# Streaming encoder step on 8 cores: attention scores as pairs of chunks in the two halves of the array, with other buffers for the keys

## The chip, the cores and the metric

The kernel is one program that runs on all 8 NeuronCores of one Trainium2 chip, with other data on each. A core has TensorE for matrix products (PE in the rows; its weight loads are PEld), VectorE (DVE), ScalarE (ACT), GpSimd (POOL), and SyncE (SP), which here issues nearly all DMA transfers. Each engine runs its own list of instructions in order, and engines wait for each other on semaphores. The metric is the time of one execution in microseconds of the slowest core. TensorE has a granted clock, which the profile gives as a share of 2.4 GHz; its two levels are 1.00 and 0.50.

## What is computed

One layer of an encoder: 2048 prompt rows and 64 sample rows with a past of 512, width 1024, 8 heads of 64. All data are float32. The part that the change touches:

```python
h = rms(x, g_pre_mix)
q, k, v, f, gate_b, gate_c, u = split(h @ w_in)
logf = log_sigmoid(f + b_f); c = cumsum(logf)          # per head
s = q @ k.T * HEAD_DIM ** -0.5 + (c_q - c_k)           # keys not after the query
o_attn = softmax(s) @ v
o_conv = gate_b * causal_conv3(gate_c * u)
x = x + rms(concat(rms(o_attn), rms(o_conv)) @ w_o)
x = x + rms(relu(rms(x) @ w_up) ** 2 @ w_down)
```

The prompt's and the sample's y, k, v, logf and the convolution's state are returned.

## The kernel before

Each core projects keys and values of all 2048 rows for itself, and owns 256 of the rows as queries (32 of each group of 256) and 8 sample rows. For near float32 precision every product is made of three: a tensor is split into a rounded part (`_hi`, by a copy on ScalarE to fp32r) and a rest (`_lo`, by a subtraction on VectorE), and TensorE adds hi.hi, hi.lo and lo.hi in PSUM.

The stages follow each other on TensorE:

1. *Key tiles* (`project`, L1241): 17 tiles of 128 rows, `t`, each 72 products (8 blocks `k` of the width, three passes, three column cuts). In the middle of tile t (after block 4, `TURN_AT`) `turn_keys(t - 1)` (L1253) transposes the finished keys of the tile before into the bank `TURN`. ScalarE runs for each t: `rows_first(t + 2)` (round the next but one `xt`, L599), `key_rows(t)` (L630 to L636), `square_rows(t + 1)` (L604), `key_turned_out(t - 1)` (L645, rounds the turned keys to `khi`). VectorE runs `rows_rest(t + 2)` (L899), `value_rows(t)` (L922 to L926), `row_scale(t + 1)`, `keys_rest(t - 1)` (L933, `klo`). SyncE loads `xn` (once the squares of the tile before are done), then `xt`, and stores `khi` and `klo` to scratch in HBM. A turn waits for the `klo` of the turn before.
2. *Input projection* (L1319): 16 weight tiles `i`: four for queries, then C, u and B of each block of the convolution. ScalarE rounds them (`in_first`, L669), VectorE makes the rest (`in_rest`, L982), three tiles ahead. `query_first` and `query_rest` (L701, L991) make `qz_hi`, with the head's queries in both halves of the 128 partitions, and `qz_lo`, with the rest in the head's own half and zeros in the other, which GpSimd writes. After tile 5 TensorE sums the forget logarithms (L1330 to L1338), VectorE adds the sums up (`forget_sums`, L1039 to L1044), TensorE turns them after tile 7 (L1341).
3. *Attention*: the scores of a head are six chunks of 128 queries by 512 keys, `CHUNKS` as (query tile, key chunk). A chunk (`score`) has the product `qz_hi` . `k_hl` (L1385), where `k_hl` holds the head's `khi` in its own half and `klo` in the other, so that one 128-deep product gives two of the three; the mask by an identity, in four of the six (L1387); and `qz_lo` . `k_hl` (L1388). Three banks hold chunks; VectorE takes each with the decay added and a maximum (L1097), ScalarE takes the exponent (`weigh`, L771). Then the head's weights are turned in eight steps (`turn_weights`, L1413) through three banks, ScalarE rounds each step (L778), VectorE makes its rest (L1106), and TensorE multiplies by the values (`value`, L1424). While head h is turned, the last two chunks of head h + 1 are made, one after step 1 and one after step 4; between the value products of head h the first four chunks of head h + 2.
4. *Output projection and the MLP* (L1471).

Keys go through three buffers of `k_hl`. Their loads (`load_keys`, L481 and L482) stand in SyncE's list: head 0 after tile 10 of the input projection, head 1 once the squares of the convolution are summed, head 2 once the convolution's part of `m` is split.

## Time and profile before

| | us |
|---|---|
| three runs, median | 611.78 (610.87 to 612.45) |
| the profiled execution | 611.75 |
| its span, slowest core (5) | 609.9 |
| spans of the cores | 603.3 to 609.9 |
| key tiles, to the last product of tile 16 | 218.6 |
| input projection, to the first score product | 287.65 |
| TensorE busy, share of the span | 95% |
| VectorE, ScalarE, GpSimd busy | 51%, 50%, 7% |

Rows come from core 5. A start is in us from the span's start; "x4" is a count of instructions; "[1.48 <-DVE xt_lo L899]" says that the engine was idle for 1.48 us and what ended that. An instruction's duration in a row holds its way through the engine, so products that follow each other at 0.23 us show 0.39 each; what TensorE can do in a time is read from the starts. Idle time in brackets with "issue" has no releaser in the profile.

### The profile page before, as it was taken

What the parts mean: (1) busy time and instruction counts of PE and PEld (TensorE: products, weight loads), DVE (VectorE), ACT (ScalarE), POOL (GpSimd) and SP (SyncE); (2) the same over time, 40 slices, a digit from 0 to 9 for tenths busy, and PEclk for the clock granted to TensorE, in tenths of its full rate; (3) what the DMA queues carried; (4) which work ended last, traced back from release to release, by engine and by line L of the source; (5) the groups of instructions that cost most, each with busy time, mean ns of one, the idle gap of its engine ahead of it and who ended that gap; (6) DMA issues with size and microseconds to landing.
All of it is one profiled execution on the core that took longest, in us unless ns stands there. A gap on an engine that the chain in (4) does not pass through costs nothing.

```text
span 609.9 us, 10168 instructions; the slowest of 8 cores (603.3 to 609.9 us)
## 1 busy us (share of the span) xinstructions
PE 576.8 (95%) x4064; PEld 552.1 (91%) x4064; DVE 311.3 (51%) x630; ACT 303.6 (50%) x536; POOL 43.4 (7%) x65
## 2 busy tenths in 40 slices
PE   6987999999999988999599997999999999999997
PEld 6987999999999988986478886999999999999996
DVE  3523632321321247852588887746876665443322
ACT  4634424423532459342466668754976663543411
POOL 0040000000000021110100000223000000000000
PEclk8987999999999999999799999999999999999999
DMA  8863555356355269433998704852575656456502
GB/s 232 275 172 103 130 181 191 117 168 217 113 141 162 61 182 295 172 82 112 227 233 237 195 35 143 303 180 70 179 236 178 186 186 206 145 172 219 163 1 71
DMA packets 43895, 101.72 MB, mean 167 GB/s; under 512 B 5700, under 2 KB 23268, under 8 KB 41544
## 3 DMA queue, kind: packets, MB, share of 16 engines
q1 hardware_dynamic: 42792, 99.61, 54.1%
q0 software_dynamic: 768, 1.18, 0.7%
q8 instruction: 32, 0.52, 0.4%
q10 hardware_dynamic: 288, 0.27, 0.1%
q14 instruction: 15, 0.12, 0.1%
HBM read 90.40 MB, written 10.65 MB: 166 GB/s over the span
## 4 chain that ended last, share of the span: by engine, by line
PE 77%; DVE 8%; ACT 7%; DMA 5%; issue 2%; SPq 0%; ACTq 0%; DVEq 0%
PE bank L1471 32%; PE bank L1241 29%; PE bank L1319 5%; DVE p_hl L1106 2%; PE bank L1424 1%; DMA k_hl<-klo_scratch 1%; PE bank L1253 1%; DMA xt_s<-xt 1%; DMA par_c<-par 1%; DMA in_raw<-wt 1%; PE bank L1385 1%; PE bank L1413 1%; PE bank L1388 1%; DVE w_lo L1114 1%; PE bank L1365 1%
## 5 line engine op out<-in xcount | busy, mean ns | idle before, releaser
L1114 DVE TENSOR_TENSOR w_lo<-raw,w_hi 128x1024 fp32r<-128x1024 f32 x68 | 83.3, 1238 | 49.6 <-ACT w_hi L766 49.4
L1241 PE MATMUL bank<-wkv_hi,xt_hi 128*128 128x384 f32 (+2 forms) x408 | 89.8, 329 | 5.9 <-DVE wkv_lo L903 4.4
L1241 PE MATMUL bank<-wkv_lo,xt_hi 128*128 128x384 f32 (+2 forms) x408 | 88.2, 325 | 0.0
L1241 PE MATMUL bank<-wkv_hi,xt_lo 128*128 128x384 f32 (+2 forms) x384 | 82.8, 325 | 0.0
L766 ACT ACTIVATE w_hi<-raw 128x1024 fp32r<-128x1024 f32 x68 | 71.0, 1056 | 17.3 <-PE bank L1471 16.1
L1241 PEld LDWEIGHTS bank<-wkv_hi,xt_hi 128*128 128x128 f32 x408 | 70.5, 193 | 6.4 <-DVE wkv_lo L903 4.6
L1241 PEld LDWEIGHTS bank<-wkv_lo,xt_hi 128*128 128x128 f32 x408 | 71.3, 193 | 0.0
L899 DVE TENSOR_TENSOR xt_lo<-xt_s,xt_hi 128x1024 fp32r<-128x1024 f32 x16 | 19.6, 1225 | 100.7 <-ACT xt_hi L599 100.6
L599 ACT ACTIVATE xt_hi<-xt_s 128x1024 fp32r<-128x1024 f32 (+1 forms) x17 | 17.6, 1037 | 106.1 <-PE bank L1241 95.2
L1241 PEld LDWEIGHTS bank<-wkv_hi,xt_lo 128*128 128x128 f32 x384 | 67.0, 193 | 0.0
L1471 PE MATMUL bank<-u_hi,w_hi 128*128 128x264 f32 x256 | 36.2, 284 | 0.5 <-DVE a_relu L1211 0.5
L1471 PE MATMUL bank<-u_hi,w_lo 128*128 128x264 f32 x256 | 36.2, 284 | 0.0
L1471 PE MATMUL bank<-u_lo,w_hi 128*128 128x264 f32 x256 | 36.1, 284 | 0.0
L1471 PEld LDWEIGHTS bank<-u_hi,w_hi 128*128 128x128 f32 x256 | 33.1, 188 | 0.7 <-DVE a_relu L1211 0.7
L1471 PEld LDWEIGHTS bank<-u_hi,w_lo 128*128 128x128 f32 x256 | 33.1, 188 | 0.0
L1471 PE MATMUL bank<-hm_hi,w_hi 128*128 128x264 f32 x224 | 31.9, 285 | 1.2 <-DVE w_lo L1114 1.2
L1471 PEld LDWEIGHTS bank<-u_lo,w_hi 128*128 128x128 f32 x256 | 33.0, 188 | 0.0
L1471 PE MATMUL bank<-hm_hi,w_lo 128*128 128x264 f32 x224 | 31.6, 284 | 0.0
L1471 PE MATMUL bank<-hm_lo,w_hi 128*128 128x264 f32 x224 | 31.6, 284 | 0.0
L778 ACT ACTIVATE p_hl<-bank 128x512 fp32r<-128x512 f32 (+3 forms) x64 | 25.6, 409 | 10.2 <-PE bank L1413 9.7
L586 POOL TENSOR_TENSOR sq_sum<-sq_sum,sq 128x264 f32<-128x264 f32 x12 | 11.9, 993 | 262.4 <-ACT sq L834 262.2
L1471 PEld LDWEIGHTS bank<-hm_hi,w_hi 128*128 128x128 f32 x224 | 28.9, 188 | 1.4 <-issue 1.4
(260 smaller groups left out, 1001.1 us busy)
## 6 DMA issues: line engine op xcount, KB each, us to landing
raw<-wt SPq DMA_DIRECT2D x68, 512.0 KB, 4.7
xt_s<-xt SPq DMA_DIRECT2D x16, 512.0 KB, 5.7
xn_s<-xn SPq DMA_DIRECT2D x16, 512.0 KB, 4.6
in_raw<-wt SPq DMA_DIRECT2D x16, 512.0 KB, 9.8
wkv_raw<-wkv SPq DMA_DIRECT2D x8, 516.0 KB, 12.6
khi_scratch<-khi SPq DMA_DIRECT2D x16, 256.0 KB, 6.0
klo_scratch<-klo SPq DMA_DIRECT2D x16, 256.0 KB, 6.2
k_hl<-khi_scratch SPq DMA_DIRECT2D x8, 512.0 KB, 7.4
```

The lines of the kernel that those rows point to most:

```text
L586: pool.tensor_tensor(total[:, :], total[:, :], part[:, j % 2, :], ALU.add).then_inc(sem(f"{parts}_added"), 1)
L599: act.activation(xt_hi[:, t % 2, :, 0:n], xt[:, t % X_SLOTS, :, 0:n], ACT.Copy).then_inc(sem("xt_hi_done"), 1)
L766: act.activation(w_hi[e % W_SLOTS][:, :, :], raw_tile(e)[:, :, :], ACT.Copy).then_inc(sem("w_hi_done"), 1)
L778: act.activation(p_valid(p_hi, j), bank_valid(T_BANK[n % 3], j), ACT.Copy).then_inc(sem("p_hi_done"), 1)
L899: dve.tensor_tensor(rest, xt[:, t % X_SLOTS, :, 0:n], xt_hi[:, t % 2, :, 0:n].bitcast(F32), ALU.subtract).then_inc(sem("xt_lo_done"), 1)
L1106: dve.tensor_tensor(p_valid(p_lo, j), bank_valid(T_BANK[n % 3], j), p_valid(p_hi, j).bitcast(F32), ALU.subtract).then_inc(sem("p_lo_done"), 1)
L1114: dve.tensor_tensor(w_lo[e % W_SLOTS][:, :, :], raw_tile(e)[:, :, :], w_hi[e % W_SLOTS][:, :, :].bitcast(F32), ALU.subtract).then_inc(sem( ...
L1241: mm = pe.matmul(b[c][:, 0:W_CUTS[c + 1] - W_CUTS[c]], x[:, t % X_SLOTS if x is xt_lo else t % 2, k, :], w[:, k, W_CUTS[c]:W_CUTS[c + 1]], ...
L1253: tr = pe.transpose(TURN[:, a * P:a * P + n], kn[0:n, a * P:(a + 1) * P], ident[0:n, 0:n])
L1319: mm = pe.matmul(b, w[:, k, :], x[:, k, :], start=(a == 0 and k == 0), stop=(a == 2 and k == KB - 1))
L1365: mm = pe.matmul(bank[5][0:SQ, :], p_s[0:n, c, :], vals_s[0:n, c, :], start=c == 0, stop=c == CB)
L1471: mm = pe.matmul(b, w[:, k, :], x[:, at + k, :], start=first and i == 0 and k == ks[0], stop=last and i == 2 and k == ks[-1])
```

## The change

The keys of a head are laid out anew: `k_hl` has the even chunks of 512 keys in the lower 64 partitions and the odd ones in the upper, for `khi` and for `klo` (`part`). Two chunks are made as a pair in two banks: first the mask for both, if there is one, then three passes, each with one 64-deep product in the lower half of the array and one in the upper. `qz_lo` gets the rest in both halves, so its zeros go. `CHUNKS` is reordered so that a pair has one query tile; the two late chunks come as one pair after step 1 of the transposes, the four early ones as pairs after value products 0 and 3. Heads 0 to 2 load their keys at other points. A weight tile of the input projection has a place of its own (`in_hi_first`), and rounding runs four tiles ahead. Tile 1's keys are turned at the end of tile 2. ScalarE and VectorE treat a tile's turned keys ahead of the next squares. `m` is split into two tensors.

```diff
-        k_hl = [Region(a, 2 * TILE).take(f"k_hl{i}", [P, SEQ], F32R) for i, a in enumerate((at_raw, at_conv, at_conv + 2 * TILE))]
+        k_hl = [Region(a, 2 * TILE).take(f"k_hl{i}", [P, 2, 2, 512], F32R) for i, a in enumerate((at_raw, at_ma, at_conv))]
...
+        def in_hi_of(i):
+            return in_hi[:, (i - 1) % IN_SLOTS] if i else in_hi_first
...
-        CHUNKS = [(0, 0), (1, 0), (0, 1), (1, 1), (1, 2), (1, 3)]
+        CHUNKS = [(0, 0), (0, 1), (1, 0), (1, 1), (1, 2), (1, 3)]
...
                 if h == 0:
                     sp.wait_ge(sem("in_multiplied"), IN_LO_SLOTS + 2)
                 elif h == 1:
+                    sp.wait_ge(sem("in_multiplied"), IN_LO_SLOTS)
+                elif h == 2:
                     sp.wait_ge(sem("o_summed"), 2)
-                elif h == 2:
-                    sp.wait_ge(sem("mc_lo_done"), 2)
+                    sp.wait_ge(sem("conv_done"), CJ)
...
-                sp.dma_start(k_hl[h % 3][own, :].bitcast(F32), khi_d[own, h // 2, :]).then_inc(sem(f"keys_loaded{h % 3}"), 16)
-                sp.dma_start(k_hl[h % 3][other, :].bitcast(F32), klo_d[own, h // 2, :]).then_inc(sem(f"keys_loaded{h % 3}"), 16)
...
+                for part, k_d in enumerate((khi_d, klo_d)):
+                    for odd in range(2):
+                        src = k_d[own, h // 2, :].rearrange("p (c o k) -> p c o k", o=2, k=512)[:, :, odd, :]
+                        sp.dma_start(k_hl[h % 3][odd * HD:(odd + 1) * HD, part, :, :].bitcast(F32), src).then_inc(sem(f"keys_loaded{h % 3}"), 16)
...
-            for half in range(2):
-                pool.memset(qz_lo[half * HD:(half + 1) * HD, 1 - half:HEADS:2, :].bitcast(F32), 0.0).then_inc(sem("q_blank"), 1)
...
-                if i == 0:
-                    act.wait_ge(sem("kv_multiplied"), RT + 1)
-                if i >= IN_SLOTS:
+                if i < 2:
+                    act.wait_ge(sem("kv_multiplied"), RT - 1 if i == 0 else RT + 1)
+                if i > IN_SLOTS:
                     act.wait_ge(sem("in_multiplied"), i - IN_SLOTS + 1)
...
                 if t == RT:
                     key_turned_out(t - 1)
                     in_first(0)
+                    in_first(1)
...
-                if i + IN_SLOTS < IN_TILES:
-                    in_first(i + IN_SLOTS)
+                if i + IN_SLOTS + 1 < IN_TILES:
+                    in_first(i + IN_SLOTS + 1)
...
-                    dve.scalar_tensor_tensor(by_piece(qz_lo[part, head, :]), own_piece(b[part, :]), HD ** -0.5, by_piece(qz_hi[part, head, :].bitcast(F32)),
-                                             ALU.mult, ALU.subtract).then_inc(sem("q_lo_done"), 1)
+                    for half in range(2):
+                        dve.scalar_tensor_tensor(by_piece(qz_lo[half * HD:(half + 1) * HD, head, :]), own_piece(b[part, :]), HD ** -0.5, by_piece(qz_hi[part, head, :].bitcast(F32)),
+                                                 ALU.mult, ALU.subtract).then_inc(sem("q_lo_done"), 1)
...
-                if m in (2, 5):
+                if m in (1, 5):
                     dve.wait_ge(sem("taken"), n + 1)
...
-                    if k == TURN_AT:
+                    if k == (TURN_AT if t > 2 else KB - 1):
                         turn_keys(t - 1)
...
+            def score_pair(h, m):
+
+                n = len(CHUNKS) * h + m
                 a, c = CHUNKS[m]
...
+                rows = slice(a * P, (a + 1) * P)
+                if n >= 2:
+                    pe.wait_ge(sem("taken"), n - 1)
...
                 if masked:
-                    pe.matmul(b[:, :], ident_r[:, :], mask_r[:, 512 * (c % 2):512 * (c % 2 + 1)], start=False, stop=False)
-                pe.matmul(b[:, :], qz_lo[:, h, rows], k_h[:, cols], start=False, stop=True).then_inc(sem("scored"), 1)
...
+                    for odd in range(2):
+                        pe.matmul(S_BANK[(n + odd) % 3][:, :], ident_r[:, :], mask_r[:, 512 * odd:512 * (odd + 1)], start=True, stop=False)
+                for i, (q, part) in enumerate(((qz_hi, 0), (qz_hi, 1), (qz_lo, 0))):
+                    for odd in range(2):
+                        half = slice(odd * HD, (odd + 1) * HD)
+                        mm = pe.matmul(S_BANK[(n + odd) % 3][:, :], q[half, h, rows], k_hl[h % 3][half, part, c // 2, :], start=not masked and i == 0, stop=i == 2)
+                        if i == 2:
+                            mm.then_inc(sem("scored"), 1)
```

On TensorE, from the end of a head's transposes into its value products, before (`p_hl` are the turned weights, `v_all` the values; chunks of head h + 2 stand singly):

```order
L1413 MATMUL bank<-ident_c,score_a_153 128x128 x6
L1424 MATMUL bank<-p_hl,v_all 128x512 x2
L1385 MATMUL bank<-k_hl_148,qz_hi 128x512
L1387 MATMUL bank<-mask_r,ident_r 128x512
L1388 MATMUL bank<-k_hl_148,qz_lo 128x512
L1424 MATMUL bank<-p_hl,v_all 128x2x224 x2
L1385 MATMUL bank<-k_hl_148,qz_hi 128x512
L1388 MATMUL bank<-k_hl_148,qz_lo 128x512
L1424 MATMUL bank<-p_hl,v_all 128x2x192 x2
L1424 MATMUL bank<-p_hl,v_all 128x2x160 x2
```

The same place on TensorE now:

```order
L1430 MATMUL bank<-ident_c,score_b_154 128x128 x8
L1441 MATMUL bank<-p_hl,v_all 128x512 x2
L1399 MATMUL bank<-mask_r,ident_r 128x512 x2
L1403 MATMUL bank<-k_hl_149,qz_hi 128x512 x4
L1403 MATMUL bank<-k_hl_149,qz_lo 128x512 x2
L1441 MATMUL bank<-p_hl,v_all 128x2x224 x2
L1441 MATMUL bank<-p_hl,v_all 128x2x192 x2
L1441 MATMUL bank<-p_hl,v_all 128x2x160 x2
L1403 MATMUL bank<-k_hl_149,qz_hi 128x512 x4
L1403 MATMUL bank<-k_hl_149,qz_lo 128x512 x2
```

Two chunks stand together as one run of products, the masks first, and eight transposes stand without a chunk between them, since both late chunks have moved ahead of them.

On ScalarE, one key tile (t = 1) before, from the rounding of `xt` to that of the turned keys:

```order
L599 ACTIVATE xt_hi<-xt_s 128x1024
L630 ACTIVATE v_all<-bank,rstd 128x5x64
L630 ACTIVATE v_all<-bank,rstd 128x3x64
L635 ACTIVATE kn<-bank,rstd 128x128
L636 ACTIVATE kn<-bank,rstd 128x384
L604 ACTIVATE xn_s,ssq<-xn_s 128x1024
L606 ACTIVATE std<-ssq,eps 128x1
L645 ACTIVATE khi<-bank 128x512
```

And now:

```order
L607 ACTIVATE xt_hi<-xt_s 128x1024
L638 ACTIVATE v_all<-bank,rstd 128x5x64
L638 ACTIVATE v_all<-bank,rstd 128x3x64
L643 ACTIVATE kn<-bank,rstd 128x128
L644 ACTIVATE kn<-bank,rstd 128x384
L653 ACTIVATE khi<-bank 128x512
L612 ACTIVATE xn_s,ssq<-xn_s 128x1024
L614 ACTIVATE std<-ssq,eps 128x1
```

The rounding of the turned keys has moved ahead of the squares and their root.

On SyncE, the loads of keys and of the forget sums (`score_a`, `score_b`, `score_c`) for the first heads, with the semaphores that each waits for, before:

```order
L481 DMA k_hl_146<-khi_scratch 64x2048 [waits in_multiplied]
L482 DMA k_hl_146<-klo_scratch 64x2048
L468 DMA score_a_153<-ncum_scratch 128x2048 [waits s_valued]
L468 DMA score_b_151<-ncum_scratch 128x2048 [waits in_multiplied]
L481 DMA k_hl_147<-khi_scratch 64x2048 [waits o_summed]
L482 DMA k_hl_147<-klo_scratch 64x2048
L468 DMA score_c_156<-ncum_scratch 128x2048 [waits s_picked]
L481 DMA k_hl_148<-khi_scratch 64x2048 [waits mc_lo_done]
L482 DMA k_hl_148<-klo_scratch 64x2048
```

And now:

```order
L491 DMA k_hl_150<-khi_scratch 64x2x512 [waits in_multiplied]
L491 DMA k_hl_150<-khi_scratch 64x2x512
L491 DMA k_hl_150<-klo_scratch 64x2x512 x2
L491 DMA k_hl_149<-khi_scratch 64x2x512 [waits in_multiplied]
L491 DMA k_hl_149<-khi_scratch 64x2x512
L491 DMA k_hl_149<-klo_scratch 64x2x512 x2
L474 DMA score_a_156<-ncum_scratch 128x2048 [waits s_valued]
L474 DMA score_b_154<-ncum_scratch 128x2048 [waits in_multiplied]
L474 DMA score_c_159<-ncum_scratch 128x2048 [waits s_picked]
L491 DMA k_hl_151<-khi_scratch 64x2x512 [waits conv_done,o_summed]
```

Head 1's keys (`k_hl_150`) now stand first, both of the first heads' keys ahead of all forget sums, and head 2's keys behind them; a head has four issues instead of two.

## Rows read from the trace of the kernel before

**Rows 1.** The page, the chain that ended last: share of the span by engine.

```profile
PE 77%; DVE 8%; ACT 7%; DMA 5%; issue 2%; SPq 0%; ACTq 0%; DVEq 0%
```

**Rows 2.** Windows: length, busy (count) of PE, PEld, DVE, ACT, POOL, clock, DMA.

```profile
50.00:52.00 2.00, 2.00 (x9) 2.00 (x9) 0.00 (x0) 0.00 (x0) 0.00 (x0) 0.50 0.41 125
...
323.40:333.40 10.00, 9.77 (x64) 8.23 (x62) 8.36 (x27) 6.72 (x14) 0.00 (x0) 1.00 0.78 200
```

**Rows 3.** Timeline, key tiles 1 to 3: start, length, engine, instruction, [idle before it].

```profile
44.57 1.06 ACT L599 ACTIVATE xt_hi<-xt_s 128x1024 fp32r<-128x1024 f32 x1 [6.72 <-DMA xt_s<-xt]
...
48.97 0.69 DVE L933 TENSOR_TENSOR klo<-bank,khi 128x512 fp32r<-128x512 f32 x1 [0.32 <-ACT khi L645]
...
49.81 1.08 PE L1253 MATMUL bank<-ident_c,kn 128*128 128x128 f32 x4 [3.13 <-DVE klo L933]
...
50.55 1.21 PE L1241 MATMUL bank<-wkv_hi,xt_hi 128*128 128x384 f32 x3
...
57.43 0.84 PE L1241 MATMUL bank<-wkv_hi,xt_hi 128*128 128x384 f32 x3
...
61.04 0.40 DVE L926 SCALAR_TENSOR_TENSOR v_all<-bank,rstd,v_all 128x192 fp32r<-128x192 f32 x1
```

**Rows 4.** Timeline of the input projection: its first product, a query rest, the forget sums.

```profile
219.88 1.28 PE L1319 MATMUL bank<-h_hi,in_hi 128*128 128x282 f32 x8 [1.30 <-ACT in_hi L669]
...
228.73 0.42 DVE L991 SCALAR_TENSOR_TENSOR qz_lo<-bank,qz_hi 64x256 fp32r<-64x256 f32 x1 [0.39 <-ACT qz_hi L701]
...
250.28 0.17 DVE L1044 SCALAR_TENSOR_TENSOR ncum<-bank,before_s 128x32 f32<-128x32 f32 x1
...
250.67 0.14 PEld L1341 LDWEIGHTS bank<-ident_c,ncum 128*128 128x128 f32 x1
```

**Rows 5.** Timeline, the start of attention.

```profile
293.24 1.74 DVE L1129 SCALAR_TENSOR_TENSOR o_conv<-o_conv,par_c,bank 128x280 f32<-128x280 f32 x4
...
298.43 0.77 PE L1385 MATMUL bank<-k_hl,qz_hi 128*128 128x512 f32 x1 [6.01 <-DMA k_hl<-klo_scratch]
...
304.60 1.69 DVE L1106 TENSOR_TENSOR p_hl<-bank,p_hl 128x512 fp32r<-128x512 f32 x3 [1.05 <-ACT p_hl L778]
```

**Rows 6.** Timeline, from the last transposes of one head to the next head's first.

```profile
327.24 0.53 PEld L1413 LDWEIGHTS bank<-ident_c,score_c 128*128 128x128 f32 x4 [0.36 <-DVE p_hl L1106]
...
327.72 0.56 ACT L778 ACTIVATE p_hl<-bank 128x128 fp32r<-128x128 f32 x2 [0.23 <-PE bank L1413]
327.74 0.30 PEld L1424 LDWEIGHTS bank<-p_hl,v_all 128*128 128x128 f32 x2
...
328.55 0.39 PE L1387 MATMUL bank<-mask_r,ident_r 128*128 128x512 f32 x1
...
328.78 0.39 PE L1388 MATMUL bank<-k_hl,qz_lo 128*128 128x512 f32 x1
...
332.51 0.86 PEld L1413 LDWEIGHTS bank<-ident_c,score_a 128*128 128x128 f32 x8
```

**Rows 7.** The chain that ended last, in order of time: start, length, what.

```profile
77.07 11.32 PE bank L1241 x72
...
334.12 0.69 DVE p_hl L1106
335.60 0.55 DVE p_hl L1106
```

**Rows 8.** Timeline, TensorE at changes between 64-deep (64*) and 128-deep (128*) products.

```profile
275.66 1.16 PE L1365 MATMUL bank<-vals_s,p_s 64*64 64x512 f32 x2
...
276.18 0.19 PEld L1365 LDWEIGHTS bank<-vals_s,p_s 128*64 128x64 f32 x2 [0.81 <-issue]
...
276.66 0.14 PEld L1365 LDWEIGHTS bank<-vals_s,p_s 128*64 128x64 f32 x1 [0.29 <-issue]
...
287.65 0.19 PEld L1385 LDWEIGHTS bank<-k_hl,qz_hi 128*128 128x128 f32 x1 [0.86 <-issue]
...
287.75 0.19 PEld L1387 LDWEIGHTS bank<-mask_r,ident_r 128*128 128x128 f32 x1
```

More of the change, by code:

```diff
@@ L212, in build_program @@
         xo_sq, std_x, rstd_x = r.take("xo_sq", [P, KB, NX]), r.take("std_x", [P, NX]), r.take("rstd_x", [P, NX])
+        in_hi_first = Region(at_x + (X_SLOTS - 1) * TILE, TILE).take("in_hi_first", [P, KB, P], F32R)
         r = Region(at_w, size_w)
@@ L225, in build_program @@
         r.at = at_small + 2 * TILE
-        m_hi, m_lo = (r.take(n, [P, KB, N], F32R) for n in ("m_hi", "m_lo"))
+        mc_hi, mc_lo = (r.take(n, [P, CJ, N], F32R) for n in ("mc_hi", "mc_lo"))
+        at_ma = r.at
+        ma_hi, ma_lo = (r.take(n, [P, CJ, N], F32R) for n in ("ma_hi", "ma_lo"))
         at_conv = r.at
@@ L470, in load_keys @@
             def load_keys(h):
-                own, other = head_half(h), head_half(h + 1)
+                own = head_half(h)
                 if h == 0:
@@ L1046, in _ @@
             in_rest(0)
+            in_rest(1)
             sample_value_rows()
-            for i in range(1, IN_SLOTS):
+            for i in range(2, IN_SLOTS + 1):
                 in_rest(i)
@@ L1303, in _ @@
             for i in range(IN_TILES):
-                s, b = i % IN_SLOTS, bank[IN_BANK[i]][:, 0:NX]
+                w_first, b = in_hi_of(i), bank[IN_BANK[i]][:, 0:NX]
                 if i < 2:
@@ L1312, in _ @@
                     in_taken(i - 4)
[L1313 removed]
+                for a, (w, x) in enumerate(((w_first, h_hi), (w_first, h_lo), (in_lo[IN_LO_SLOT[i]], h_hi))):
                     if a == 0:
@@ L1382, in score @@
                 if m == 0:
-                    pe.wait_ge(sem(f"keys_loaded{h % 3}"), 32 * (h // 3 + 1))
-                b, k_h, masked = S_BANK[n % 3], k_hl[h % 3], a == 0 or c >= 2
-                pe.matmul(b[:, :], qz_hi[:, h, rows], k_h[:, cols], start=True, stop=False)
+                    pe.wait_ge(sem(f"keys_loaded{h % 3}"), 64 * (h // 3 + 1))
+                masked = a == 0 or c >= 2
                 if masked:
-                    pe.matmul(b[:, :], ident_r[:, :], mask_r[:, 512 * (c % 2):512 * (c % 2 + 1)], start=False, stop=False)
-                pe.matmul(b[:, :], qz_lo[:, h, rows], k_h[:, cols], start=False, stop=True).then_inc(sem("scored"), 1)
-            for m in range(len(CHUNKS)):
-                score(0, m)
+                    for odd in range(2):
[6 more added lines that the diff above has]
+                            mm.then_inc(sem("scored"), 1)
+            for m in range(0, len(CHUNKS), 2):
+                score_pair(0, m)
                 if m == 0:
@@ L1396, in _ @@
             turn_rms(ATT_BANK[:, P:], rstd_o, O_ROWS, O_PARTS).then_inc(sem("o_turned"), 1)
-            for m in AHEAD:
-                score(1, m)
+            for m in AHEAD[::2]:
+                score_pair(1, m)
             def turn_weights(h, j):
@@ L1441, in _ @@
                     turn_weights(h, j)
-                    if h + 1 < HEADS and j in (1, 4):
-                        score(h + 1, BESIDE[j // 4])
+                    if h + 1 < HEADS and j == 1:
+                        score_pair(h + 1, BESIDE[0])
                     if h and j == 3:
@@ L1447, in _ @@
                     value(h, j)
-                    if h + 2 < HEADS and j in (0, 1, 3, 5):
-                        score(h + 2, (0, 1, 3, 5).index(j))
+                    if h + 2 < HEADS and j in (0, 3):
+                        score_pair(h + 2, AHEAD[2 * (j // 3)])
             fold_values(HEADS - 1)
@@ L1483, in _ @@
                 pe.wait_ge(sem("w_lo_done"), n + 1)
-                part(n, n, range(CJ, KB), m_hi, m_lo, True, False)
+                part(n, n, range(CJ, KB), mc_hi, mc_lo, True, False, -CJ)
                 if n == 2:
@@ L1496, in _ @@
             for n in range(4):
-                part(n, n, range(0, CJ), m_hi, m_lo, False, True).then_inc(sem("block_done"), 1)
+                part(n, n, range(0, CJ), ma_hi, ma_lo, False, True).then_inc(sem("block_done"), 1)
             for n in range(4, MIX_TILES):
@@ L1500, in _ @@
                 pe.wait_ge(sem("w_lo_done"), n + 1)
-                part(n, n, range(CJ, KB), m_hi, m_lo, True, False)
-                part(n, n, range(0, CJ), m_hi, m_lo, False, True).then_inc(sem("block_done"), 1)
+                part(n, n, range(CJ, KB), mc_hi, mc_lo, True, False, -CJ)
+                part(n, n, range(0, CJ), ma_hi, ma_lo, False, True).then_inc(sem("block_done"), 1)
             sum_squares(bank[7], 0)
```

69 lines of the change are left out of this document (32 added, 37 removed).

## Prediction

> **What bounds the kernel now.** I read the page's chain first: TensorE holds 77% of it [rows 1], so I looked for the stretches in which TensorE is not fed or runs low. Two windows stand for what I found [rows 2]: at 50 to 52 us it works at half its clock (0.50), and one head of attention keeps it busy for 9.77 of 10.00 us at full clock. Then I read the timeline at each such place.
>
> At the second key tile ScalarE waits 6.72 us for `xt`; the rest of tile 0's keys comes from VectorE only at 48.97, and TensorE, which must turn tile 1's keys in the middle of tile 2, has stood 3.13 us when it goes on at 49.81 [rows 3]. The half clock of rows 2 follows that stop.
>
> In the input projection TensorE stands 1.30 us at 219.88, and turns the forget sums at 250.67, just when VectorE has them [rows 4]. Before head 1's scores it stands 6.01 us for keys [rows 5].
>
> Inside a head the period is a loop over three engines [rows 6, 7]. The transposes start at 332.51; VectorE's rests of the turned weights run without a gap from 334.12 on; the last transposes wait for those rests (0.36 us at 327.24, one head earlier), and the value products start right behind (327.74). From there TensorE's weight loads stand close together until the next head's transposes, 4.8 us later at 332.51.
>
> **The change, part by part.** The sum is made against the profiled execution, 611.75 us; the median of the runs is 611.78, so nothing is added for that.
>
> *Key tiles, -4.3.* Tile 1's keys are now turned after tile 2's last product. When TensorE stopped at 46.7 (49.81 - 3.13), 27 of tile 2's 72 products were left; 72 take 11.32 us at full clock [rows 7], so 27 take 4.2 and end at 50.9. ScalarE now rounds a tile's keys ahead of squaring the next rows, 1.3 us earlier than before, so the turn finds its keys. With the turn and the sum over `xo` (0.5 each) tile 3 starts near 51.9 instead of 57.43: 5.5 gained. What is late next is the `xt` of two tiles on: its load is issued behind that squaring, near 49.3, and lands up to 6.7 us later, near 56. From there to the keys' rest it was 4.7 us (57.43 to the end of the values at 61.44, and 0.7), so 60.7, where TensorE asks for it at 59.0. I give 1.2 of these 1.7 back. Ends: -5.5 with no such wait, -2.7 with all of it and 1.1 of low clock; the stop of 3.13 us cost 2.2 in that way (6.9 us from 50.55 to 57.43 for 4.7 us of work).
>
> *Input projection, +2.1.* Tile 0 is rounded before the last key products end, so the stop of 1.30 us at 219.88 goes, and the loads behind start 1.2 us earlier. Against that both halves of `qz_lo` are written: eight more rests of 0.42 on VectorE, 3.4 us (two memsets leave POOL, where nothing waits for them). VectorE ends a chain here: after the logarithms it does rests, the first gate and the forget sums with little idle time up to 250.28, and TensorE's transposes of the sums stand right behind, 250.67 [rows 4]. One more pair of rests lies behind the logarithms (0.7 with what overlaps), and they end some 0.5 later for the rests ahead of them and because ScalarE rounds one tile more first. So the sums end near 251.8, +1.1. TensorE comes there earlier, near 249, and stands almost 3 us, about as long as in rows 3, where 2.2 were lost to the clock; I take 1.0 for that. Ends: -1.5, where the earlier start is kept whole, and +3.6.
>
> *Start of attention, -2.7.* Head 1's keys are loaded before head 0's, so the 6.01 us go. VectorE is next: it first does head 0's six chunks and the four `o_conv` products (1.74 us, [rows 5]). With the slower pairs (below), each waiting for the chunk before it to be taken, the six end near 294.8, the four at 296.6, head 1's first two chunks at 298, ScalarE's exponents of those at 299.6. The first rests of the weights stood at 304.60; now the first stands at 300.2, and the third, which has one more pair ahead of it, at 302.4 where it stood at 305.7: 3.3. TensorE stands some 1.8 us near 296, and I take off 0.6 for a chance of low clock. Ends: -5 and -1.8. The keys' loads have more and smaller pieces (2 KB runs, four issues for two), on a queue and with a lead of more than a head; I cost them at nothing, and they cost what head 1's did if that lead is gone.
>
> *Scores, +6.4.* A product takes 0.23 us (328.55 to 328.78, [rows 6]), so a pair of chunks cost six of them (1.38) with a mask and four (0.92) without. Now it is two mask products and three passes of two half-deep products. No row shows two such products in two halves of the array. Bounds: 0.23 a pass if they run beside each other, 0.46 if not. I take 0.23: the halves share neither rows, weights nor a bank, and weight loads run beside products already. The upper half's first weights come 0.10 later (287.65 to 287.75, [rows 8]), so three passes are 0.79. Each pair also changes the depth twice. In rows 8 a `vals_s` product takes 0.43 (at 276.66 a weight load of 0.14 and 0.29 of idle time); the second 64-deep one starts at 275.66, its columns are in at 276.09, and only at 276.18 are the 128-deep weights loaded, which elsewhere load while the product ahead still runs. Behind the 64-deep `diag_s` the scores' weights stand idle for 0.86 in the same way. So a change costs 0.09 of emptying and a weight load of 0.10 that nothing hides: 0.20. Bounds: 0, if that belongs to plain fp32 alone, and 0.20; I take 0.20, the only price that the rows have. A masked pair is then 0.46 + 0.20 + 0.79 + 0.20 = 1.65 and an unmasked one 1.19: each 0.27 slower, though it has a product less.
>
> In the value phase that is two pairs, +0.54 in heads 0 to 5: 3.2. Among the transposes both late chunks now stand between the second and the third step. The third step's weights loaded 0.86 + 0.54 behind 332.51, at 333.91; now it is 0.86 + 1.55, at 334.92. From there to VectorE's third rest it takes 0.70 to ScalarE (0.48 from 327.24 to 327.72, two transposes more) and 0.52 on ScalarE: 336.14, where VectorE came to it at 335.60 [rows 7]. What follows stands in order behind it: +0.54 in heads 1 to 6, 3.2. The new order of the chunks lets ScalarE weigh a head's first half about 1 us sooner, and the first rest comes sooner for it; the third is late all the same. Ends of this part: -2.7, with free changes and no stagger, and +6.4.
>
> The other buffers of `m` cost nothing: the same work stands in the same places.
>
> Sum: -4.3 + 2.1 - 2.7 + 6.4 = +1.5, and 611.75 + 1.5 = **613.3**.
>
> The Trainium skill (TensorE: Matmul & The Clock Gate, The mechanism) has products in different row groups start about 4 ns apart, their weight loads overlapping. No run here shows it. By that the stagger of 0.10 goes from each pair, which is 1.2 in the value phases and 1.2 among the transposes, and the whole is an estimated 610.9.
>
> **The rivals.** (1) *The change of depth is hidden*, its weights loading ahead as all others do. For it: the rows of it all stand beside plain fp32 products; against it: every one shows the gap. A pair then saves 0.23, the start of attention gives -4.6 and the scores -2.7: 611.75 - 4.3 + 2.1 - 4.6 - 2.7 = 602.3. (2) *The halves don't run beside each other*: six products of 0.23 for three passes, 0.58 more a pair, twice in the value phase and once among the transposes, 1.74 a head over six heads, 10.4, and 0.7 at the start: 624.4, slower than before. It decides from about 0.34 a pass on. For it: no row shows two halves at once; against it: other rows, weights and banks. (3) *TensorE doesn't set a head's time*, and half of the 6.4 hides: 610. Against it: 9.77 busy of 10.00. It is counted with the forecast's spread.
>
> **How the numbers follow.** Chances: the forecast 0.55, its own range 608 to 618; (1) 0.32; (2) 0.10; 0.03 for a new wait that I haven't placed, slower. What a measurement can tell from no change is about 0.3%, 1.8 us: 609.9 to 613.6. Inside the forecast faster, same and slower are 0.22, 0.36 and 0.42. So faster is 0.12 + 0.31 = 0.43, same 0.20 + 0.01 = 0.21, slower 0.23 + 0.13 = 0.36. The range 602 to 619 leaves out (2), the unplaced wait and a part of (1).
>
> **What would show it.** Right: no wait for VectorE's keys near 47 us and a short one near 59; a wait of TensorE for the forget sums near 249; none for keys; two halves of a pass about 0.1 us apart; weights loaded 0.1 us behind the last columns at each change of depth; heads of about 11 us. Wrong: heads below 10 us (a change is cheap), heads of 12.5 us (the halves don't overlap), or TensorE reaching the forget sums after VectorE.

## The result and the profile after

The changed kernel is slower than the kernel before by 1.07%: ratio 1.0107, interval 1.0074 to 1.0139, which on 611.8 us is 6.5 us; it rests on two executions of the changed kernel. The profiled execution took 619.38 us, its slowest core (again core 5) has a span of 617.6 where it had 609.9. On all eight cores some executions of any kernel here find one die at a lower granted clock and take some per cent longer; the comparisons leave those out.

The page of the changed kernel, the chain that ended last, answers to [rows 1]; TensorE's share has grown from 77% to 81%, ScalarE's has shrunk:

```profile
PE 81%; DVE 9%; ACT 4%; DMA 4%; issue 2%; SPq 0%; DVEq 0%; ACTq 0%
```

Three windows of core 5 after the change (length, busy and count of PE, PEld, DVE, ACT, POOL, clock, DMA), the places of [rows 2] and the start of attention:

```profile
60.00:62.00 2.00, 2.00 (x8) 2.00 (x8) 1.97 (x3) 0.00 (x0) 0.00 (x0) 0.50 0.68 186
288.00:305.00 17.00, 15.09 (x78) 9.06 (x77) 10.54 (x31) 8.21 (x12) 2.87 (x3) 0.72 0.86 222
326.36:337.18 10.82, 10.13 (x69) 7.26 (x68) 8.14 (x27) 6.74 (x13) 0.00 (x0) 1.00 0.72 196
```

The half clock of tile 2 has moved to tile 3 (60 to 62). The start of attention has a mean clock of 0.72, and one head, at full clock, takes 10.82 us where it took 9.95.

By stages on core 5, from first products and the chain of waits:

| core 5 | before | after | moved by | predicted |
|---|---|---|---|---|
| key tiles: first full run of 72 products | 77.07 | 73.28 | -3.8 | -4.3 |
| input projection: first score product | 287.65 | 291.09 | +7.2 | +2.1 |
| start of attention: first value product | 307.87 | 310.49 | -0.8 | -2.7 |
| heads: last head's first value product | 375.80 | 383.52 | +5.1 | +6.4 |
| the rest, to the span's end | 609.9 | 617.6 | 0.0 | 0 |

*Key tiles.* The timeline of core 5, against [rows 3]:

```profile
44.77 1.06 ACT L607 ACTIVATE xt_hi<-xt_s 128x1024 fp32r<-128x1024 f32 x1 [6.79 <-DMA xt_s<-xt]
...
47.93 0.68 DVE L942 TENSOR_TENSOR klo<-bank,khi 128x512 fp32r<-128x512 f32 x1
...
49.36 0.60 PE L1264 MATMUL bank<-ident_c,kn 128*128 128x128 f32 x4
...
50.06 0.85 PE L1252 MATMUL bank<-wkv_hi,xt_hi 128*128 128x384 f32 x3
...
59.35 0.63 PE L1264 MATMUL bank<-ident_c,kn 128*128 128x128 f32 x4 [1.86 <-DVE klo L942]
...
60.56 1.06 PE L1252 MATMUL bank<-wkv_lo,xt_hi 128*128 128x384 f32 x3
```

The stop of 3.13 us is gone: the rest of tile 0's keys ends 1.0 before the turn asks for it, and tile 3 starts at 50.06 instead of 57.43. Then the next but one `xt` is late, as foreseen: 1.86 us at 59.35 and three products in 1.06 us behind it, the half clock. Of the other cores only core 1 shows that wait (0.99). Part of the gain on core 5 isn't the change's: at 38 us, ahead of what it moves here, TensorE stands for 1.48 us before and 1.49 after, but from 38 to 42 the granted clock was 0.57 before and 1.00 after, which makes some 1.6 us. On other cores that clock is low in either kernel.

*Input projection.* The chain of waits on core 5 (start, length, what):

```profile
234.50 1.01 DVE l_exp L1030
236.70 1.23 DVE in_lo L991
240.05 2.36 DVE in_lo L991 x2
...
248.31 0.48 PE bank L1352
249.00 10.46 PE bank L1330 x72
...
263.48 6.51 PE bank L1330 x48
270.07 1.06 ACT in_hi L677
271.14 1.28 ACT L752
272.44 0.88 ACT nck_s L752 x2
273.85 4.85 PE bank L1330 x24
```

and the same in the timeline, with the idle time:

```profile
215.12 1.28 PE L1330 MATMUL bank<-h_hi,in_hi_first 128*128 128x282 f32 x8 [0.34 <-ACT in_hi_first L677]
...
248.31 0.48 PE L1352 MATMUL bank<-ident_c,ncum 128*128 128x128 f32 x1 [2.98 <-DVE ncum L1054]
...
273.36 0.24 PE L1366 MATMUL bank<-ident_c,nck_s 64*64 64x64 f32 x1 [3.39 <-ACT nck_s L752]
```

The same place on core 5 before the change:

```profile
271.41 0.24 PE L1355 MATMUL bank<-ident_c,nck_s 64*64 64x64 f32 x1 [0.25 <-ACT nck_s L743]
```

Two stops of 3 us, not one. The first is the forget sums. The second, behind tile 12, is the exponent of the sample scores (`nck_s`). ScalarE rounds a weight tile (270.07), loads a table (271.14) and only then takes the exponent (272.44); the 24 products behind it take 4.85 us where 3.35 is their time at full clock. Before the change the same three instructions already ended 0.25 us late; now they stand behind the products of one more weight tile. Three tiles, 72 products, took 9.46 us, so one takes 3.15, and 0.25 + 3.15 = 3.40.

*Start of attention*, timeline of core 5, against [rows 5]:

```profile
295.26 1.07 PE L1399 MATMUL bank<-mask_r,ident_r 128*128 128x512 f32 x2 [0.79 <-DVE maxes L1108]
...
302.28 1.22 PE L1403 MATMUL bank<-k_hl,qz_hi 64*128 64x512 f32 x4 [0.79 <-DVE maxes L1108]
...
305.64 1.42 DVE L1117 TENSOR_TENSOR p_hl<-bank,p_hl 128x512 fp32r<-128x512 f32 x2 [0.29 <-ACT p_hl L787]
```

No wait for keys is left. TensorE waits for VectorE's chunks instead, in pieces of 0.8 us, and from 295 to 305 each group of four half-deep products takes 1.22 us; inside the heads it takes 0.73.

*One head*, weight loads and products of core 5, against [rows 6]:

```profile
322.40 0.30 PEld L1403 LDWEIGHTS bank<-k_hl,qz_hi 64*128 64x128 f32 x4 [0.36 <-issue]
...
323.30 1.05 PEld L1441 LDWEIGHTS bank<-p_hl,v_all 128*128 128x128 f32 x6 [0.37 <-issue]
...
324.54 0.30 PEld L1403 LDWEIGHTS bank<-k_hl,qz_hi 64*128 64x128 f32 x4 [0.19 <-issue]
...
325.44 0.98 PEld L1441 LDWEIGHTS bank<-p_hl,v_all 128*128 128x128 f32 x8 [0.37 <-issue]
```

```profile
321.85 0.62 PE L1399 MATMUL bank<-mask_r,ident_r 128*128 128x512 f32 x2
322.40 0.73 PE L1403 MATMUL bank<-k_hl,qz_hi 64*128 64x512 f32 x4
...
322.41 0.73 PE L1403 MATMUL bank<-k_hl,qz_hi 64*128 64x512 f32 x3
...
322.74 0.39 PE L1403 MATMUL bank<-k_hl,qz_hi 64*128 64x512 f32 x2
322.97 0.40 PE L1403 MATMUL bank<-k_hl,qz_lo 64*128 64x512 f32 x2
```

The second block shows one run of products from later and later windows: its x4 row begins with the first product, x3 with the second, x2 with the third. The two halves of the first pass start at 322.40 and 322.41; the next passes follow at 322.74 and 322.97. So a pass of two products takes 0.23 us and there is no stagger. Each change of depth stands as a weight load with idle time ahead of it: the two masks from 321.85, 0.23 each, are in at 322.31, and the half-deep weights load from 322.40 to 322.50; the last pass is in at 323.20, and the value weights load from 323.30 to 323.40. A masked pair takes 1.55 us (321.85 to 323.40), an unmasked one 1.09.

Among the transposes, the same core one head on:

```profile
326.36 0.86 PEld L1430 LDWEIGHTS bank<-ident_c,score_c 128*128 128x128 f32 x8
...
328.75 0.86 PEld L1430 LDWEIGHTS bank<-ident_c,score_c 128*128 128x128 f32 x8 [0.36 <-DVE p_hl L1117]
...
329.44 0.88 ACT L787 ACTIVATE p_hl<-bank 128x384 fp32r<-128x384 f32 x2 [1.07 <-PE bank L1430]
...
329.96 0.56 DVE L1117 TENSOR_TENSOR p_hl<-bank,p_hl 128x384 fp32r<-128x384 f32 x1 [0.72 <-ACT p_hl L787]
...
332.08 0.30 PEld L1441 LDWEIGHTS bank<-p_hl,v_all 128*128 128x128 f32 x2
```

The third step's weights load 2.39 behind the first's (1.40 before), VectorE gets to its third rest 3.60 behind (3.09 before [rows 6, 7]) and waits 0.72 for it, and the value products come 5.72 behind instead of 5.2. That is 0.54 a head here and 0.33 in the value phase.

### The profile page after: what moved, and what is told of

Its sections match the earlier page's. It is cut to its first block, busy times and chain, and to the rows that moved or that the text cites. A ratio compares the mean times of both kernels' runs of the same rounds, so it can differ in the third digit from the quotient of the medians.

```text
span 617.6 us, 10286 instructions; the slowest of 8 cores (610.4 to 617.6 us)
## 1 busy us (share of the span) xinstructions
PE 583.0 (94%) x4112; PEld 546.1 (88%) x4112; DVE 312.4 (51%) x638; ACT 304.2 (49%) x536; POOL 41.2 (7%) x63
## 4 chain that ended last, share of the span: by engine, by line
PE 81%; DVE 9%; ACT 4%; DMA 4%; issue 2%; SPq 0%; DVEq 0%; ACTq 0%
PE bank L1488 32%; PE bank L1252 29%; PE bank L1330 5%; PE bank L1403 4%; PE bank L1430 3%; PE bank L1441 3%; PE bank L1399 1%; DVE in_lo L991 1%; DMA par_c<-par 1%; DMA in_raw<-wt 1%; DVE qz_lo L1001 1%; PE bank L1264 1%; DMA xt_s<-xt 1%; DVE p_hl L1117 1%; DVE w_lo L1125 1%
## 5 line engine op out<-in xcount | busy, mean ns | idle before, releaser
L775 ACT ACTIVATE w_hi<-raw 128x1024 fp32r<-128x1024 f32 x68 | 71.0, 1055 | 18.2 <-PE bank L1488 16.1
L1488 PE MATMUL bank<-hm_hi,w_hi 128*128 128x264 f32 x224 | 31.9, 285 | 1.2 <-DVE w_lo L1125 1.2
L1117 DVE TENSOR_TENSOR p_hl<-bank,p_hl 128x512 fp32r<-128x512 f32 (+3 forms) x64 | 26.9, 451 | 9.7 <-ACT p_hl L787 9.5
```

Source lines behind the costliest of these rows:

```text
L775: act.activation(w_hi[e % W_SLOTS][:, :, :], raw_tile(e)[:, :, :], ACT.Copy).then_inc(sem("w_hi_done"), 1)
L1117: dve.tensor_tensor(p_valid(p_lo, j), bank_valid(T_BANK[n % 3], j), p_valid(p_hi, j).bitcast(F32), ALU.subtract).then_inc(sem("p_lo_done"), 1)
L1488: mm = pe.matmul(b, w[:, k, :], x[:, at + k, :], start=first and i == 0 and k == ks[0], stop=last and i == 2 and k == ks[-1])
```

## The experiments

Each is the changed kernel with an edit whose main lines are shown, and is compared with the kernel before as the change itself was (1.0107). The table has medians of the eight cores of the profiled executions, read from TensorE's first product of each stage: when the input projection starts; how long from there to the turn of the forget sums; from that to the turn of the exponents; to the first score product; to the first value product (with the lowest and the highest core where they differ); and a head. Experiment 10 ran ahead of 4 and 11, whose expectations use its 602.0.

| kernel | start | to sums | to exponents | to scores | to values | head |
|---|---|---|---|---|---|---|
| before | 216.9 | 30.9 | 20.6 | 16.2 | 20.0 (18.2 to 20.7) | 9.95 |
| changed | 211.9 | 33.5 | 23.8 | 17.8 | 17.1 (16.3 to 19.4) | 10.81 |
| 1: 128-deep pairs | 211.5 | 31.4 | 23.8 | 18.2 | 15.9 | 10.35 |
| 2: masks between | 212.1 | 33.6 | 25.1 | 18.5 | 17.8 (17.1 to 22.4) | 11.61 |
| 3: same half | 212.0 | 35.5 | 23.8 | 17.7 | 25.3 (19.1 to 26.3) | 12.89 |
| 4: singles | 212.8 | 31.9 | 23.8 | 18.2 | 14.4 | 9.95 |
| 5: three ahead | 212.0 | 35.2 | 20.6 | 16.2 | 18.0 (16.3 to 18.3) | 10.81 |
| 6: exponent first | 211.8 | 34.1 | 20.4 | 16.2 | 18.5 (16.3 to 19.4) | 10.81 |
| 7: sums first | 212.2 | 31.4 | 23.7 | 18.8 | 18.6 (16.3 to 19.4) | 10.81 |
| 8: late keys | 212.3 | 34.3 | 23.8 | 17.8 | 24.1 (22.4 to 24.3) | 10.81 |
| 9: key tiles as before | 216.2 | 35.7 | 23.8 | 17.7 | 17.8 (16.3 to 19.4) | 10.81 |
| 10: singles, both waits out | 212.5 | 30.2 | 20.3 | 16.2 | 14.4 | 9.95 |
| 11: pairs, both waits out | 212.4 | 31.5 | 20.3 | 16.2 | 17.8 (16.3 to 19.4) | 10.81 |

**1. The depth alone.**

```diff
-                for i, (q, part) in enumerate(((qz_hi, 0), (qz_hi, 1), (qz_lo, 0))):
...
-                        mm = pe.matmul(S_BANK[(n + odd) % 3][:, :], q[half, h, rows], k_hl[h % 3][half, part, c // 2, :], start=not masked and i == 0, stop=i == 2)
+                for i, q in enumerate((qz_hi, qz_lo)):
...
+                        mm = pe.matmul(S_BANK[(n + odd) % 3][:, :], q[:, h, rows], k_hl[h % 3][:, 512 * (c + odd):512 * (c + odd + 1)], start=not masked and i == 0, stop=i == 1)
```

> The changed kernel with 128-deep scores: the pairs, their order and their places stay, but a head's khi and klo lie one above the other as before, qz_lo has zeros again in the other half, and a pair is two masks, two products with qz_hi and two with qz_lo. Theory (two changes of depth at 0.20 each cost more than the product that a chunk saves): a pair falls from 1.55 to 1.38 us and from 1.09 to 0.92; a head, 10.82 now, loses 0.34 in the value phase and 0.17 among the transposes, 10.3; with eight rests of qz_lo fewer the forget sums are some 2 us sooner. 619.4 - 3.1 - 2 = about 614. Rival (the slower heads come from the late pair's place between the second and third transposes, not from the depth): heads stay at 10.7 to 10.8, about 617.

Ratio 1.0013 (0.9997 to 1.0028), 612.6 us; heads of 10.35. Timeline of core 5, one value phase and the transposes behind it:

```profile
315.96 0.30 PEld L1441 LDWEIGHTS bank<-p_hl,v_all 128*128 128x128 f32 x2
...
317.70 1.18 PEld L1441 LDWEIGHTS bank<-p_hl,v_all 128*128 128x128 f32 x6
...
320.72 0.86 PEld L1430 LDWEIGHTS bank<-ident_c,score_c 128*128 128x128 f32 x8
...
324.19 0.56 DVE L1118 TENSOR_TENSOR p_hl<-bank,p_hl 128x384 fp32r<-128x384 f32 x1 [0.59 <-ACT p_hl L789]
```

No idle time stands ahead of the value weights, and the value phase is back at 4.76 (315.96 to 320.72). The depth accounts for 0.46 of the 0.86 that a head lost. The other 0.40 stays with pairs of 128-deep products: VectorE's third rest still comes 3.47 behind the first transposes, for the late pair stands whole ahead of the third step.

**2. Twice the changes of depth.** The masks of a pair go between its first and second pass:

```diff
-                if masked:
-                    for odd in range(2):
-                        pe.matmul(S_BANK[(n + odd) % 3][:, :], ident_r[:, :], mask_r[:, 512 * odd:512 * (odd + 1)], start=True, stop=False)
...
+                    if masked and i == 0:
+                        for odd in range(2):
+                            pe.matmul(S_BANK[(n + odd) % 3][:, :], ident_r[:, :], mask_r[:, 512 * odd:512 * (odd + 1)], start=False, stop=False)
```

> The changed kernel with the two mask products of a masked pair between the first and the second pass instead of ahead of the first: the same products, two more changes of depth for each masked pair. Theory (a change of depth costs 0.20 by itself, whatever stands on its sides): 0.40 more for a masked pair, two of them a head, so heads of 11.6 instead of 10.82, six heads 4.8, and about 1 at the start: 625. Rival (what costs is the start and the end of the run of 64-deep products against the value products, not the change): heads stay near 10.8 and the time near 619.4.

Ratio 1.0250 (1.0229 to 1.0271), 8.7 us over the change; heads of 11.61, 0.80 more, and on the slowest cores 3.0 more at the start of attention (22.4 against 19.4). Weight loads of core 5:

```profile
317.88 0.19 PEld L1400 LDWEIGHTS bank<-k_hl,qz_hi 64*128 64x128 f32 x2 [0.37 <-DVE maxes L1108]
318.31 0.30 PEld L1405 LDWEIGHTS bank<-mask_r,ident_r 128*128 128x128 f32 x2 [0.24 <-issue]
318.98 0.19 PEld L1400 LDWEIGHTS bank<-k_hl,qz_hi 64*128 64x128 f32 x2 [0.37 <-issue]
```

The same products cost 0.40 more for each masked pair: a change of depth costs 0.20, on either side and beside fp32r products too. The Trainium skill (TensorEngine Tiling (Array Packing), Key Properties) says that changing the tiling mode drains TensorE, while going from tile to tile doesn't. The trace agrees, and these runs put the price at 0.20 us.

**3. Both products of a pass in the same half.**

```diff
-                        half = slice(odd * HD, (odd + 1) * HD)
+                        half = slice(0, HD)
```

> The changed kernel with both products of a pass in the lower half of the array (the odd chunk's scores then come from the even chunk's keys and are not the reference's); the number of products, their size, their banks and their places stay. Theory (two halves of the array work at the same time, and a pass of two products takes 0.23 us because of that): a pass takes 0.46, a pair 0.69 more, and with two pairs in the value phase and one among the transposes a head takes 10.82 + 2.07 = 12.9 us; six heads 12.4 and about 2 at the start: 634. Rival (a 64-deep product takes half the time of a 128-deep one, so that halves need not overlap): heads stay at 10.82 and the time near 619.4.

Ratio 1.0453 (1.0423 to 1.0484), heads of 12.89; the start of attention takes 8.2 more than in the change (25.3 against 17.1) where 2 were expected. Timeline of core 2, TensorE:

```profile
329.39 0.63 PE L1399 MATMUL bank<-mask_r,ident_r 128*128 128x512 f32 x2
329.95 1.19 PE L1403 MATMUL bank<-k_hl,qz_hi 64*128 64x512 f32 x4
330.99 0.63 PE L1403 MATMUL bank<-k_hl,qz_lo 64*128 64x512 f32 x2
```

Four products take 0.94 (from the first weights at 330.05 to 330.99). A half-deep product is no faster than a deep one; what the halves save is that two run at once, 0.23 a pass and 2.08 a head.

**4. The scores alone as before**: experiment 1, and the chunks singly in their old order and places.

```diff
-                        score_pair(h + 1, BESIDE[0])
+                        score(h + 1, BESIDE[j // 4])
```

> The changed kernel with the scores alone as before: 128-deep single chunks in their old order and places, qz_lo with zeros in the other half; key tiles, rounding four ahead, key loads and buffers stay as changed. Theory (the scores cost 5.2 in the heads, 2 to 5 at the start of attention and 2.5 at VectorE's rests, and the two waits of the input projection are not theirs): the wait for the exponent stays, 23.8 us between the two turns instead of 20.3, and 17.7 behind it; so 602.0 + 3.4 + 1.5 + about 1 for the forget sums = 608, faster than the kernel before. Rival (without the second rests the waits of the input projection vanish too): 603.

Ratio 0.9944 (0.9920 to 0.9968). It ran on another chip, on which the kernel before took 622.5 us, so only the ratio counts; on 611.8 it is 608.4. Heads are 9.95 again, the first score product to the first value product takes 14.4 on every core, and the wait for the exponent stays (23.8). With all else of the change kept, the scores as pairs cost 1.6%, 10 us.

**5. Rounding three ahead.**

```diff
-                if i + IN_SLOTS + 1 < IN_TILES:
-                    in_first(i + IN_SLOTS + 1)
+                if i + IN_SLOTS < IN_TILES:
+                    in_first(i + IN_SLOTS)
```

> The changed kernel, but the weight tiles of the input projection are rounded three ahead as before, not four; tile 0 keeps its place of its own. Theory (the rounding of tile 15, which waits for tile 12, stands on ScalarE ahead of the exponent of the sample scores, and TensorE stands 3.4 us for that behind tile 12): the wait goes back to 0.3, the half clock behind it goes too (1.5), so 619.4 - 4.6 = about 614.8. Rival (the wait at the exponent only takes the place of a later one, at the start of attention): the time stays within 1 us of 619.4.

The time rests on one execution, of 614.1 us, which is too little for a ratio. The wait for the exponent went (20.6 and 16.2, as before the change), but 1.7 came back earlier: TensorE stood for a weight tile's rest on VectorE. That the second half of `qz_lo` is why VectorE now needs the tile of lead fits the kernel before, which did without both, but no run here shows it alone. Timeline of core 5:

```profile
233.46 2.25 PE L1329 MATMUL bank<-h_hi,in_lo 128*128 128x282 f32 x8 [2.47 <-DVE in_lo L990]
```

**6. The exponent ahead of the rounding**, four ahead kept:

```diff
-                if i + IN_SLOTS + 1 < IN_TILES:
-                    in_first(i + IN_SLOTS + 1)
-
-                if i == 11:
+                if i == 10:
                     act.wait_ge(sem("s_nmax_done"), 1)
...
+                if i + IN_SLOTS + 1 < IN_TILES:
+                    in_first(i + IN_SLOTS + 1)
```

and VectorE's maximum ahead of its rest in the same way.

> The changed kernel, still rounding four tiles ahead, but ScalarE takes the exponent of the sample scores ahead of the rounding of tile 14, and VectorE takes their maximum ahead of the rest of tile 14. Theory (TensorE's 3.4 us behind tile 12 are the exponent's place in ScalarE's list): from the turn of the forget sums to the turn of the exponents 20.6 us on every core, as before the change, instead of 23.8 to 25.3, and from there to the first score product 16.2 instead of 17.7: 4.6 less, about 614.5. Rival (an exponent that is late for another reason, VectorE's maximum or the sample scores themselves): 23.8 stays, within 1 us of 619.4.

Ratio 1.0054 (1.0035 to 1.0073), 3.3 us over the kernel before instead of 6.5. Timeline of core 5:

```profile
260.40 0.78 ACT L749 ACTIVATE nck_s<-nck_s,snmax 64x576 f32<-64x576 f32 x1 [0.84 <-DVE snmax L1087]
...
266.11 0.24 PE L1365 MATMUL bank<-ident_c,nck_s 64*64 64x64 f32 x1
```

The exponent is ready almost 5 us ahead and nothing is waited for: 20.4 and 16.2 instead of 23.8 and 17.8, 5.0 by the medians. The gain in time is smaller than that. More cores had the low clock at the start of attention in this execution; whether the one follows from the other these runs don't settle.

**7. The forget sums earlier.**

```diff
-                if i == 6:
+                if i == 5:
                     forget_sums()
```

> The changed kernel with VectorE's forget sums one tile earlier in its list, ahead of the first gate and of a rest. Theory (TensorE's 3.0 us for the forget sums and 1.1 of low clock behind it are VectorE's late arrival, 2 us of it from the second half of qz_lo): the sums end near 244.7, ahead of TensorE at 245.3, and 4.1 us go: 615.3. Rival (the gate, which is now 2.2 us later, makes TensorE wait for a bank, or the exponent of the sample scores takes the gain): within 1 us of 619.4.

Ratio 1.0093 (1.0072 to 1.0113): the wait for the sums is gone, 2.1 of the 4.1 come out of that stretch, and less than 1 us out of the time. On core 5 the chain goes through the logarithms instead, and their products take longer (1.52 instead of 1.10):

```profile
235.50 1.52 PE bank L1341 x8
...
247.47 9.46 PE bank L1330 x72
```

The 72 products behind the sums are at full clock again (9.46, as before the change; 10.46 with the wait). The theory of the wait holds, that of its whole price doesn't. The exponent's wait stands behind it unmoved (23.7), and what comes after is longer by the medians (18.8 and 18.6 instead of 17.8 and 17.1); on core 5 the 24 products behind the exponent take 5.75 us instead of 4.85. Why the low clock lasts longer there these runs don't settle.

**8. Head 1's keys late again.**

```diff
-            load_keys(1)
             load_keys(0)
...
+            load_scores(1)
+            load_keys(1)
```

> The changed kernel with head 1's keys loaded behind the sums of the convolution's squares, behind head 0's keys and the first two loads of forget sums, as before; buffers and layout stay as changed. Theory (early keys are worth what the prediction gave them, 2.7): TensorE stands some 5 us for keys again ahead of head 1's first pair, and from the first score product to the first value product it takes 20 us, instead of 16.3 to 19.4: 1 to 3 us slower than 619.4, about 621. Rival (VectorE's six chunks, not the keys, set that stretch now): within 0.5 us.

Ratio 1.0246 (1.0217 to 1.0276), 8.5 over the change, where 1 to 3 were expected. Timeline of core 5:

```profile
303.31 1.19 PE L1400 MATMUL bank<-mask_r,ident_r 128*128 128x512 f32 x2 [4.16 <-DMA k_hl<-klo_scratch]
```

The stop is 4.2, and the stretch grows from 17.1 to 24.1. So early keys are worth about 7 us in the changed kernel; it shows only 2.9 of it against the kernel before because with keys as late the pairs take 24.1 where the kernel before takes 20.0.

**9. Key tiles as before.**

```diff
-                    if k == (TURN_AT if t > 2 else KB - 1):
+                    if k == TURN_AT:
```

and ScalarE's and VectorE's old order.

> The changed kernel with the key tiles as before: tile 1's keys turned in the middle of tile 2, the squares and their root ahead of the rounding of the turned keys on ScalarE, and VectorE's scale ahead of its rest. Theory (this part of the change is worth 4.0 us, the shift of the input projection's start less what its first tile's own place gives): 623.4, with TensorE standing 3.1 us in tile 2 again. Rival (the waits in the input projection, which is fed by transfers and by VectorE, take back what the key tiles give): below 621.

Ratio 1.0166 (1.0141 to 1.0190), 3.6 over the change; the input projection starts 4.3 later in the median. This part gives what was forecast, and the waits behind it take little back.

**10. Singles with both waits out**: the edits of 4, 6 and 7 together.

> The key tiles, the early keys with their buffers and the first weight tile's own place from the change; 128-deep single chunks in the places of the kernel before; the exponent and the maximum of the sample scores ahead of tile 14, and the forget sums one tile earlier. Theory (the change has two parts that gain, 4 to 5 at the key tiles and up to 4 at the start of attention, and three that lose, the depth, the pairs' places and two waits in the input projection): heads of 9.95, input projection from first product to first score product 67.8 as before, start of attention 15 to 17: 611.8 - 4.9 - 4 = about 603. Rival (pieces that gain alone are taken back by the next limit): no faster than 610.

Ratio 0.9827 (0.9808 to 0.9847), 602.0 us, 10.6 faster than the kernel before. Window of core 5 from the first score product on:

```profile
280.00:295.00 15.00, 12.39 (x71) 9.61 (x72) 12.62 (x39) 10.64 (x19) 2.42 (x2) 1.00 0.99 262
```

Full clock, and the values begin 14.4 behind the first score product.

**11. The pairs with both waits out**: the edits of 6 and 7.

> The changed kernel with both waits of the input projection taken out: the exponent and the maximum of the sample scores ahead of tile 14, and the forget sums one tile earlier. It differs from the kernel of singles (602.0) only in the scores: 64-deep pairs, both halves of qz_lo, the order of the chunks. Theory (the pairs cost 0.86 a head over six heads, 5.2, some 2 in the input projection for VectorE's eight rests, and 2 to 5 at the start of attention, where VectorE takes each pair before the next): 602.0 + 5.2 + 2 + 3.5 = about 613, no faster than the kernel before. Rival (without the two waits the clock stays up and the start of attention takes 16.3 on every core): 610 or less.

Ratio 0.9997 (0.9981 to 1.0013), 611.9 us. The 6.5 us of the change go with its two waits; what it gains at the key tiles and the keys then pays for the pairs. They cost 10 us against experiment 10, which differs only in the scores and what they need: by the medians 5.2 in six heads, 3.4 at the start of attention and 1.3 ahead of the forget sums.

## Why the prediction was right or wrong

The forecast was 613.3, a little slower, with the halves side by side, the change of depth paid for, and heads of about 11. What came is 618.3, just past the forecast case's own range of 608 to 618 and inside the whole one, 602 to 619. On core 5 the parts are off by 5.1 at the input projection, 1.9 at the start of attention, 0.5 at the key tiles and -1.3 at the scores; that they partly cancel is luck.

- *Key tiles, -4.3*: right in mechanism, and on core 5 right in size partly by luck. No wait near 47, a short one near 59 (1.86, forecast 1.7). But tile 3 starts 7.4 earlier where 5.5 were forecast, 1.6 of it from the clock between 38 and 42 us; and 3.6 are given back, not 1.2, as the half clock behind the wait costs about as much as the wait. Experiment 9, which takes this part alone back, measures 4.3 by the median and 3.6 in time.
- *Input projection, +2.1*: this step failed, by 5.1. The stop for the forget sums was as forecast: 2.98 for "almost 3", the sums 1.3 later than the key tiles' shift alone would put them (forecast 1.1), and 1.0 of low clock (10.46 against 9.46). Its cause is partly shown: with the rests of `qz_lo` halved again (experiment 1) the stretch to the sums is 2.1 shorter. What the prediction did not see is the second stop, 3.39 us and 1.5 of low clock. It took "ScalarE rounds one tile more first" into account for the sums alone. But each rounding now waits for a tile more, and behind the rounding of tile 15, which waits for tile 12's products, stands the exponent that TensorE needs right behind tile 12. TensorE then waits for rounding, table load and exponent, 1.06 + 1.28 + 0.9. The kernel before had the same order one tile earlier, and its row at 271.41 with 0.25 us of waiting said that there was no slack to give. Experiment 6 moves that one step and the wait is gone.
- *Start of attention, -2.7*: right in mechanism, mis-sized by 1.9 on core 5. The key stall went, VectorE was next, TensorE stood ahead of the third pair. The term "0.6 for a chance of low clock" was the wrong one: on core 5 ten microseconds ran at half clock. On four of the eight cores the clock stayed up and the stretch took 16.3, 3.7 less than before; the slowest core sets the time. The two signs of the term measure -5.6 for early keys with single chunks (20.0 to 14.4, experiment 10) and +2.7 for the pairs (14.4 to 17.1).
- *Scores, +6.4*: +5.1. Halves at once: right, and the opposite costs 2.08 a head. The change of depth at 0.20: right, shown by doubling it. The stagger of 0.10 is not there, so a masked pair takes 1.55, not 1.65, and the value phase loses 0.33, not 0.54. The transposes lose 0.54, as forecast. By the Trainium skill (TensorE: Matmul & The Clock Gate, The mechanism) products of different row groups start some 4 ns apart; the trace agrees as far as its steps of 0.01 go, with 322.40 and 322.41.
- *The rivals.* (1) falls: a hidden change of depth would have left no idle time at 322.40 and 323.30. (2) falls by the starts of the halves and experiment 3. (3) falls: TensorE has 10.13 busy of 10.82, and in experiments 2 and 3 a head grew by the whole of what was added on TensorE (0.80 for 0.80, 2.08 for 2.07).

Of the chances, 0.36 stood on slower, less than on faster, 0.43. The forecast case itself was the right one; what took the time from its 613.3 past 618 were a wait behind a moved instruction and the clock of single cores.

## What to carry to other kernels

Two half-deep products at once save one full product, but going into that layout and out of it costs 0.20 us each time: three passes for four products gained 0.23 and paid 0.40. It wants many passes between two changes of depth, not three. When work is issued further ahead, the waits in front of it move too: look in each in-order queue for the instruction that now stands behind a later wait, and ask who needs it and how little it waited before. And a change of several parts is best taken apart: here key tiles and early keys gave 4 and 6 us, the pairs took those 10 back, and two waits of the input projection cost the 6.5 that were left.

## What the runs showed of the hardware

A 64-deep product of 512 columns takes the same 0.23 us as a 128-deep one; two in the two halves start 0.01 us apart. The change between the depths costs 0.20 us each way for fp32r too. The same program in the same execution ran the start of attention at a mean clock of 0.72 on core 5 (TensorE busy 15.09 of 17.00) and at 1.00 on core 0:

```profile
288.00:305.00 17.00, 13.08 (x86) 8.07 (x86) 13.20 (x42) 10.74 (x19) 2.42 (x2) 1.00 0.84 234
```

In that execution the cores with a clock of 1.00 in this window (0, 4, 6 and 7) took 16.3 us from the first score product to the first value product, those with 0.70 to 0.72 (1, 2 and 5) 19.4. With early keys and single chunks, or pairs of 128-deep products, that stretch took the same time on every core (14.4 and 15.9). Why the half-deep pairs split the cores is left open.
